# Three tiles of x and most constants requested later, and expert blocks in another order

### What does this kernel compute?

```python
def layer_forward(x, c, gla_state0, dsa_fn, ...):
    sh_a, sc_a, g_a, sh_m, sc_m, g_m = ada_modulation(c, w_ada, b_ada)   # silu(c) @ w_ada + b_ada
    h = modulate(rms_norm(x, norm1_g), sh_a, sc_a)                       # h * (1 + scale) + shift
    gq, gk, gv, glog, gr, dq, dk, dv, iq, ik, iw = project_heads(h, w_in, ...)
    gla_state, go = gla_scan(gla_state0, gq, gk, gv, glog, ...)          # gated linear attention
    mix = concat([gla_output(go, gr, ...), dsa_fn(dq, dk, dv, iq, ik, iw)])  # and sparse attention
    x = x + g_a * (mix @ w_out)
    h2 = modulate(rms_norm(x, norm2_g), sh_m, sc_m)
    return x + g_m * hmoe(h2, ...), ...

def hmoe(h, ...):                          # one of 4 groups, then 2 of its 4 experts, for each token
    for e in range(16):
        a = silu(h @ w_eg[e]) * (h @ w_eu[e])
        out = out + gates[..., e:e+1] * (a @ w_ed[e])
```

### What does the change do?

The constants are split: the identity, the ones and the epsilon (257 columns) come first, the rest behind the key weights. Tiles 6 to 8 of x are requested behind the key weights too. Their squares, scaling, turns and modulation are done between the key projections: turns 6 and 7 behind projection 3, turn 8 behind projection 4, and projection 6 waits for them.

Of the expert blocks, half 1 of the even steps now runs backward from the last block in use, so its first expert is always the last one (15), as half 0 begins with expert 0. The other three streams ascend, their numbers capped below the blocks that the backward stream takes; a capped number repeats a block. The weights of step 0 are requested ahead of the routing result. The rows for the end (`gate_m`, `final_g`) are requested when the logits are done.

```diff
-    block_start = BLK * np.array([STREAM * (2 * (j % 2) + half) + j // 2 for half in range(2) for j in range(STEPS)])
+    block_cap = BLK * np.array([(FAR if half else j // 2) if j % 2 == 0 else STREAM * (1 + half) + j // 2 for half in range(2) for j in range(STEPS)])
+    block_shift = -BLK * np.array([1 + j // 2 if j % 2 == 0 and half == 1 else STREAM + 1 for half in range(2) for j in range(STEPS)])
...
# SyncE's queue
-            sp.dma_start(const[:, :], a["const"]).then_inc(s_const, 16)
+            sp.dma_start(const[:, 0:N_FIRST], a["const"][:, 0:N_FIRST]).then_inc(s_const, 16)
...
             for k in range(KT):
-                load_x(k)
+                if k in (0, 2):
+                    load_x(k // 2)
                 sp.dma_start(ada_ring0[k], w_ada[k][:, 0:ADA_W]).then_inc(s_ada[k] if k < 4 else s_ada_late[k - 4], 16)
             sp.dma_start(w_dsa[:, :, 0:256], w_in[:, :, C_DKV:C_IQ]).then_inc(s_w_dsa, 16)
             sp.dma_start(w_dsa[:, :, 256:W_KEYS], w_in[:, :, C_IK:IN_TOTAL]).then_inc(s_w_dsa, 16)
+            load_x(2)
+            sp.dma_start(const[:, N_FIRST:], a["const"][:, N_FIRST:]).then_inc(s_w_iq, 16)
             sp.dma_start(w_dsa[:, :, W_KEYS:W_KEYS + W_IQ], w_in[:, :, C_IQ:C_IK]).then_inc(s_w_iq, 16)
...
-            sp.wait_ge(s_h2_turned, TILES)
+            sp.wait_ge(s_out_projected, TILES)
+            load_gate_up(0, 1, NE - 1, {})
             sp.wait_ge(s_h2, TILES)
             load_gate_up(0, 0, 0, {})
+            load_down(0, 1, NE - 1, {})
             load_down(0, 0, 0, {})
             sp.wait_ge(s_routed, EXPERTS_KNOWN)
...
-            fetch_gate_up(0)
             sp.wait_ge(s_xs[0], 16)
-            for j in range(STEPS):
+            fetch_gate_up(1)
+            fetch_down(1)
+            fetch_gate_up(2)
+            for j in range(2, STEPS):
...
# GpSimd: moved here from behind the first gathers
+            pool.wait_ge(s_logits, TILES)
+            rep_rows(gate_m, 5, s_tailw)
+            pool.dma_start(final_g, a["final_norm_g"].unsqueeze(0).to_broadcast([P, D])).then_inc(s_tailw, 16)
             pool.wait_ge(s_ids_known, 1)
...
# TensorE
-            for k in range(KT - 1):
+            for k in range(KT):
                 ada_first(k)
-                turn_x_tile(k)
-            ada_first(KT - 1)
-            turn_x_tile(KT - 1)
+                if k < X_FIRST:
+                    turn_x_tile(k)
...
-                for _ in range(n):
-                    pe.matmul(psum[:, 3, :], ident, const[:, 0:512], start=True, stop=True)
+                for _ in range(2 * n):
+                    pe.matmul(psum[:, 3, 0:2 * P], ident, const[:, 0:2 * P], start=True, stop=True)
...
-            turn_x_tile(KT)
             keep_clock(2)
...
+                if i == 3:
+                    pe.wait_ge(s_mod1, 2)
+                    turn_x_tile(6)
+                    turn_x_tile(7)
+                if i == 4:
+                    turn_x_tile(8)
...
# ScalarE, behind the evacuations of projections 0 and 1
+                if i == 0:
+                    own.wait()
+                    square_x(6)
+                    square_x(7)
+                if i == 1:
+                    square_x(8)
+                    scale_x(2)
...
# VectorE, behind the modulation of tiles 0 to 5
+            for i in range(X_FIRST, TILES):
+                scale_rows(i)
+            for i in range(X_FIRST, TILES):
+                keep_x_t(i)
...
+            for k in range(KT):
+                own.did(dve.tensor_scalar(h_t[:, k, at_t], h_t[:, k, at_t], gain1_t[:, k, 0:1], shift1_t[:, k, 0:1], ALU.mult, ALU.add))
...
# VectorE, the block tables, ahead of the operation that finds the experts
+            block_at = own.did(dve.scalar_tensor_tensor(block_col[0:BLOCKS, :], block_cols[:, 1:2], all_ended[0:BLOCKS, :], block_cols[:, 0:1],
+                                                        ALU.add, ALU.min))
+            own.did(dve.scalar_tensor_tensor(block16, K("block_shift"), all_ended, K("block_cap"), ALU.add, ALU.min))
```

More of the change, by code:

```diff
@@ L33 @@
 MOD_DVE = 5
+X_FIRST = 6
+N_FIRST = 2 * P + 1
 H_FIRST = 2
@@ L44 @@
 STREAM = STEPS // 2
-assert BLOCKS == 4 * STREAM
+assert BLOCKS == 4 * STREAM and NE > STREAM
+FAR = 2 * BLOCKS
 SLOTS = BLOCKS * BLK
@@ L75, in constants @@
     same = n[:, None] // DT == n[None, :] // DT
-    block_start = BLK * np.array([STREAM * (2 * (j % 2) + half) + j // 2 for half in range(2) for j in range(STEPS)])
+    block_cap = BLK * np.array([(FAR if half else j // 2) if j % 2 == 0 else STREAM * (1 + half) + j // 2 for half in range(2) for j in range(STEPS)])
+    block_shift = -BLK * np.array([1 + j // 2 if j % 2 == 0 and half == 1 else STREAM + 1 for half in range(2) for j in range(STEPS)])
     parts = {
         "ident": (s == t),
+        "ones": np.ones((P, P)),
+        "eps": np.full((P, 1), EPS),
         "s_le_t": (s <= t),
@@ L81, in constants @@
         "s_lt_t": (s < t),
-        "ones": np.ones((P, P)),
         "samp_rows": np.concatenate([(s == DT * (4 * half + t // 32) + t % DT) for half in range(2)], axis=1),
@@ L89, in constants @@
                                       for of_set in range(2) for half in range(2)], axis=1),
-        "block_start": np.broadcast_to(block_start[None, :], (P, BLOCKS)),
-        "block_col": np.pad(block_start, (0, P - BLOCKS))[:, None],
+        "block_cap": np.broadcast_to(block_cap[None, :], (P, BLOCKS)),
+        "block_shift": np.broadcast_to(block_shift[None, :], (P, BLOCKS)),
+        "block_cols": np.pad(np.stack([block_cap, block_shift], axis=1), ((0, P - BLOCKS), (0, 0))),
         "token_no": (P * np.arange(TILES)[None, :] + s) * (P * np.arange(TILES)[None, :] + s < TOK),
@@ L95, in constants @@
         "low_bits": np.broadcast_to([2.0 ** (LOW_BITS - 1 - i) for i in range(LOW_BITS)], (P, LOW_BITS)),
-        "eps": np.full((P, 1), EPS),
         "one": np.ones((P, 1)),
@@ L280, in hybrid_decoder_step @@
         s_h_t = sem("s_h1_t")
-        s_h_rest = sem("s_h1_rest_t")
+        s_h_act = sem("s_h1_act_t")
+        x_bank = lambda i: (6 if i % 2 == 0 else 0 if i < X_FIRST else 4)
         s_w_dsa = sem("s_w_dsa")
@@ L371, in hybrid_decoder_step @@
         pair_block = at16(R0 + 1300, 2 * TILES)
+        block_col = at(R0 + 1309, 1)
         col9 = at(R0 + 1352, 4, TILES)
@@ L606, in load_x @@
             def load_x(k):
-                if k % 2 == 0 and k // 2 < TILES // 3:
-                    for i in range(3 * (k // 2), 3 * (k // 2) + 3):
-                        sp.dma_start(x_in[i][0:rows(i), :], x_dram(i)).then_inc(s_x[k // 2], 16)
+                for i in range(3 * k, 3 * k + 3):
+                    sp.dma_start(x_in[i][0:rows(i), :], x_dram(i)).then_inc(s_x[k], 16)
             for k in range(KT):
-                load_x(k)
+                if k in (0, 2):
+                    load_x(k // 2)
                 sp.dma_start(ada_ring0[k], w_ada[k][:, 0:ADA_W]).then_inc(s_ada[k] if k < 4 else s_ada_late[k - 4], 16)
@@ L707, in fetch_gate_up @@
                 e, is_new = {}, {}
-                for half in range(1 if j == 0 else 0, 2):
+                for half in range(2):
                     e[half] = sp.value_load(expert_i[0:1, half, j:j + 1], min_val=0, max_val=NE - 1)
@@ L762, in _ @@
             pool.wait_ge(s_evac, job_of["tm_dsa", NT, 0] + 1)
+            pool.wait_ge(s_w_iq, 32)
             own.did(pool.memset(iw_spread[:, :, :], 0.0))
@@ L853, in _ @@
             pool.tensor_copy(place16, K("place_no"))
-            pool.tensor_copy(block16, K("block_start"))
             pool.tensor_copy(token16, K("token_no")).then_inc(s_pool_steps, 1)
@@ L873, in _ @@
                     gather_x(j + GATHERED_BEFORE)
-                if j == 0:
-                    rep_rows(gate_m, 5, s_tailw)
-                    pool.dma_start(final_g, a["final_norm_g"].unsqueeze(0).to_broadcast([P, D])).then_inc(s_tailw, 16)
                 if j >= GATHERED_BEFORE:
@@ L941, in turn_x_tile @@
                 for k in range(KT):
-                    t = pe.transpose(psum[:, (0 if i % 2 else 6) + k // 4, (k % 4) * rows(i):(k % 4 + 1) * rows(i)],
+                    t = pe.transpose(psum[:, x_bank(i) + k // 4, (k % 4) * rows(i):(k % 4 + 1) * rows(i)],
                                      x_in[i][0:rows(i), k * P:(k + 1) * P], ident[0:rows(i), 0:rows(i)])
                 t.then_inc(s_x_turned, 1)
-            for k in range(KT - 1):
+            for k in range(KT):
                 ada_first(k)
-                turn_x_tile(k)
-            ada_first(KT - 1)
-            turn_x_tile(KT - 1)
+                if k < X_FIRST:
+                    turn_x_tile(k)
             def keep_clock(n):
-                for _ in range(n):
-                    pe.matmul(psum[:, 3, :], ident, const[:, 0:512], start=True, stop=True)
+                for _ in range(2 * n):
+                    pe.matmul(psum[:, 3, 0:2 * P], ident, const[:, 0:2 * P], start=True, stop=True)
             pe.wait_ge(s_ada_m, 1)
@@ L972, in project @@
```

(83 more changed lines are left out.)

### Where does the old version spend its time?

How to read it: one execution, slowest core, us unless ns; L and a number is a source line. 1 busy time by engine, 2 the same in 40 slices (tenths; PEclk the granted TensorE clock), 3 DMA queues, 4 the chain that set the end, 5 groups by cost and what they waited for, 6 DMA issues and landing times. The chain is left out here.

```text
span 1137.0 us, 14995 instructions
## 1 busy us (share of the span) xinstructions
PE 1045.4 (92%) x4892; PEld 483.2 (42%) x4892; DVE 603.1 (53%) x1300; ACT 414.2 (36%) x920; POOL 121.9 (11%) x197
## 2 busy tenths in 40 slices
PE   4899989999999998979999999954999999999946
PEld 2464433344555445544444444432433333333312
DVE  2500799999899999676664233353122222222246
ACT  5421853540595533666776011120111111111113
POOL 0302000000000031330000000002011111111042
PEclk9899999999999998899999999975999999999988
DMA  8703516620500041562001122136988583776448
GB/s 336 244 9 96 222 46 255 220 77 0 112 1 1 1 139 34 168 194 47 1 1 38 37 74 75 61 134 232 377 335 339 206 310 129 265 271 243 185 149 345
DMA packets 72565, 170.81 MB, mean 150 GB/s; under 512 B 26567, under 2 KB 43063, under 8 KB 62121
## 3 DMA queue, kind: packets, MB, share of 16 engines
q1 hardware_dynamic: 57996, 122.77, 30.9%
q0 software_dynamic: 14496, 47.12, 11.5%
HBM read 237.18 MB, written 23.91 MB: 230 GB/s over the span
## 5 line engine op out<-in xcount | busy, mean ns | idle before, releaser
L1478 PE MATMUL psum<-mem 128*64 128x512 f32 x768 | 174.4, 608 | 1.6 <-ACT mem L1952 1.1
L1000 PE MATMUL psum<-mem 128*128 128x512 f32 (+1 forms) x384 | 147.8, 541 | 1.4 <-DVE mem L2020 0.8
L1020 PE MATMUL psum<-mem 128*128 128x512 f32 x320 | 140.7, 595 | 0.0
L1390 PE MATMUL psum<-mem 128*128 128x512 f32 x256 | 111.1, 592 | 0.6 <-issue 0.6
L1000 PEld LDWEIGHTS psum<-mem 128*128 128x128 f32 x384 | 71.6, 190 | 69.0 <-issue 58.8
L1478 PEld LDWEIGHTS psum<-mem 128*64 128x64 f32 x768 | 54.2, 140 | 103.8 <-issue 99.7
L1020 PEld LDWEIGHTS psum<-mem 128*128 128x128 f32 x320 | 59.9, 190 | 77.6 <-issue 76.3
L1502 PE MATMUL psum<-mem 128*64 128x512 f32 x384 | 87.6, 598 | 2.4 <-DVE mem L2534 2.4
L2542 DVE TENSOR_TENSOR mem<-psum,mem 128x256 f32<-128x256 f32 x24 | 10.2, 425 | 148.9 <-ACT mem L1960 148.9
L2116 DVE TENSOR_SCALAR_CACHE_REDUCE marks<-mem,top_try_low 128x384 uint16<-128x384 uint16 (+2 forms) x96 | 84.5, 942 | 0.6
L2116 DVE TENSOR_SCALAR_CACHE_REDUCE marks<-mem,top_try 128x384 bf16<-128x384 bf16 (+2 forms) x90 | 79.2, 942 | 0.5
(11 more groups left out here) (398 smaller groups left out, 1369.6 us busy)
## 6 DMA issues: line engine op xcount, KB each, us to landing
mem<-in_w_exp_gate SPq DMA_DIRECT2D x48, 1024.0 KB
mem<-in_w_exp_up SPq DMA_DIRECT2D x48, 1024.0 KB
mem<-in_w_exp_down SPq DMA_DIRECT2D x48, 1024.0 KB
mem<-in_w_ada SPq DMA_DIRECT2D x24, 1024.0 KB, 14.9
y_of_slot<-mem POOLq DMA_DIRECT2D x24, 512.0 KB, 4.0
mem<-in_x_prompt SPq DMA_DIRECT2D x16, 512.0 KB, 5.0
mem<-in_w_in SPq DMA_DIRECT2D x3, 2048.0 KB, 7.6
h_rows<-mem POOLq DMA_DIRECT2D x8, 512.0 KB, 2.9
```

The source lines that it names most:

```text
L1000: mm = pe.matmul(bank[0:rows(i), 0:width], h_t[:, k, cols(i)], w[:, k, 0:width], start=(k == 0), stop=(k == KT - 1))
L1020: mm = pe.matmul(bank[:, 0:n_t], w[:, k, c0:c0 + P], h_t[:, k, t0:t0 + n_t], start=(k == 0), stop=(k == KT - 1))
L1390: mm = pe.matmul(psum[0:r, 2 * (i % 2) + c, :], mix_t[:, k, cols(i)], w_out[:, k, c * 512:(c + 1) * 512], start=(k == 0), stop=(k == KT - 1))
L1478: mm = pe.matmul(psum[half_rows(half), 2 + u, :].rearrange("p (n f) -> p n f", n=2), x_slot_t[:, u, k, half_rows(half)], gate_up_w[2 * u + ...
```

### How fast was the old version?

| | before |
|---|---|
| time, median of 3 | 1136.13 us |
| profiled execution | 1138.7 us, span 1137.0 us |
| TensorE (PE) busy | 1045.4 us, 92% of the span |
| VectorE (DVE), ScalarE (ACT), GpSimd (POOL) busy | 53%, 36%, 11% |
| PE busy and granted clock, 0 to 30 us | 14.30 us, 1.00 |
| 30 to 45 us | 12.96 us, 0.77 |
| 60 to 75 us | 15.00 us, 1.00 |
| 750 to 765 us | 5.76 us, 0.53 |
| 765 to 780 us | 4.24 us, 0.50 |
| 780 to 800 us | 15.48 us, 0.70 |
| 800 to 1000 us | 199.55 us, 0.99 |
| longest waits of PE for DMA | 15.0 us for rows of `y_of_slot`, 8.0 us for rows of `h_rows`, 7.4 us for `w_ada` |

### Did it help?

Faster: a run takes 0.69% less time than it did.

The kernel with the change took 1131.63 us (median of 6 runs, 1130.16 to 1133.16); the kernel before, beside it, 1136.54 us (1135.29 to 1140.26). The ratio is 0.9931 with a 95% interval of 0.991 to 0.9952. On a second chip, where the kernel before took 1138.85 us, the changed one took 1131.88 us, a ratio of 0.994 (0.9921 to 0.9959). The ratio is an estimate over all the runs and not the quotient of the two medians, which is 0.9957 on the first chip (4.9 us) and 0.9939 on the second (7.0 us). So the gain is 0.4 to 0.7%, 5 to 8 us.

The account below looks back on a forecast made before the run. The prediction took DMA to bound the first 46 us, then TensorE nearly without a gap until routing, and TensorE the 24 expert steps; 1136.1 - 1.6 (front) - 2.8 (expert stage) = 1131.7 us, range 1128 to 1135.5.

Parts of the forecast that it names:

- same: Whole kernel: the outcome between faster (chance 0.35) and slower (0.08), given chance 0.57.
- The first projection starts near 41.7 us, 4.8 us sooner: Front: fewer bytes ahead of the fifth modulation weight (4.0 us) and two turns fewer start it near 41.7, not 46.5 us.
- The three turns give back 2.9 us, tile 6 may wait 0.3 us: Key projections: moved turns cost TensorE 1.09 + 1.09 + about 0.7 us; tile 6 may wait for VectorE's late modulation.
- The front nets 1.6 us: Front: 4.8 us sooner, less 2.9 us of turns and 0.3 us of waiting, leaves 1.6 us.
- The gather lands 2.8 us sooner: Expert stage: without step 0's weights beside it, the first gather lands near 780.6 instead of 783.4 us.
- The 0.45 us wait for step 1's weights should go: Expert stage: TensorE's 0.45 us wait for the weights of step 1 disappears.
- Two more VectorE operations cost 0.4 us: Expert stage: two added VectorE operations before the block table cost 0.4 us.
- Slower, if TensorE stays at half clock in the front: Front: fewer turns between weights leave TensorE at half clock; two projections take 9 us longer, 1140.7 us; slower had chance 0.08.

### Why was the prediction right in its time, and which terms were wrong?

The forecast was 1131.7 us from 1136.1 us, by 1.6 us from the front and 2.8 us from the expert stage. Measured were 1131.63 us from 1136.54 us, and 1131.88 us from 1138.85 us on a second chip, ratios of 0.9931 and 0.994. The time is met, and "same", the outcome that was given the best chance (0.57), fits a change of under 1%. That it is met to 0.1 us is partly luck: against 4.4 us forecast, the gain was 4.9 and 7.0 us by the medians and 7.8 and 6.8 us by the ratios. The gain was put too small, and most of what was missing is in the expert stage.

**The main cause.** The expert half of the change alone (the order of the blocks, step 0's weights and the rows for the end requested early) measured 0.9949 (0.9934 to 0.9964) of the kernel before, 5.8 us; the front half alone (constants and three tiles of x later) 0.999 (0.9978 to 1.0001), 1.1 us. Their product is the 0.994 of both. The first gather of rows for the experts used to run beside 2 MB of step 0's weights: TensorE waited 8.03, 8.06 and 8.13 us for it in the three kernels that do so, and 5.20, 5.28, 5.81 and 6.00 us in four executions with the weights in place beforehand. Put back behind the routing result they raised the wait to 7.02 us, in an otherwise changed kernel. Without these weights beside it the gather came 2.0 to 2.8 us sooner. The first two steps behind it were 1.7 us shorter in the mean, and two added operations of VectorE cost 0.3 us; together 3.4 to 4.2 us. What makes up the rest of the 5.8 us is open; the interval (4.1 to 7.5 us) does not ask for more than 4.1 us.

The Trainium skill, page "DMA: Bandwidth & Descriptors", section "Queues, rings and completion order", says that each DMA engine takes the queues it has work for in turn, a packet at a time. The traces agree in that the gather's wait goes with the weights in flight beside it (8.03 to 8.13 us with 2 MB requested 1.1 us ahead, 7.02 us with them 2.7 us ahead, 5.20 to 6.00 us with none); no run here shows the turns themselves.

**"The first projection starts near 41.7 us, 4.8 us sooner": right in size, its parts less so.** It came at 41.57 us, 4.94 us sooner, in the profiled execution; in the five executions with the whole front half it came at 40.22 to 41.72 us. The last modulation product came 5.6 to 5.9 us sooner in all five (40.70 us before, 34.79 to 35.05 us). Where it ran at 2.4 GHz (1.06 and 1.07 us) the projection followed at 40.22 and 40.52 us. Where it took 1.59 to 1.76 us the projection followed at 41.57 to 41.72 us, and `keep_clock` (matmuls that only keep TensorE busy) took 3.62 us, against 1.98 us before, with a granted clock of 0.50 from 38 to 40 us. In the profiled execution the projection came directly behind `keep_clock`, while VectorE's part of the first modulated tiles was ready at 40.75 us:

```profile
39.05 1.70 DVE L2061 TENSOR_SCALAR mem<-mem,gain_t,shift_t 128x256 f32<-128x256 f32 x5
```

The forecast took 4.0 us from the bytes (1.2 us of it from the constants: 0.52 MB over 420 GB/s) and 0.8 us from two turns. Splitting the constants alone gave 2.23 us: the first modulation product, which waits for the first 1 MB of weights, came at 12.38 us with only the constants split, and at 14.36 us before. The constants travel early, at a lower rate: from 3 to 7.5 us the DMA moved 232 to 274 GB/s in the kernel before, and by an estimate 0.52 MB at that rate take 1.9 to 2.2 us. The three tiles of x (288 rows of 4 KB are 1.18 MB, not 1.15) and the turns then gave 2.6 to 4.1 us (44.28 us against 41.72 and 40.22 us), where 3.6 us were forecast.

**"The three turns give back 2.9 us, tile 6 may wait 0.3 us": right in kind, a little large.** The lead fell from 4.94 to 2.42 us, 2.5 us, over the two places where the turns now stand; projection 6 did not wait.

**"The front nets 1.6 us": consistent, not sharply measured.** In the traces 2.0 to 3.7 us were left at 124 us in five executions with the whole front half. In the time it is 1.1 us, with an interval from 0 to 2.5 us. Where the difference goes was not settled: between 450 and 505 us, where nothing is changed, the same instructions ran at either clock (granted 0.50 from 470 to 475 us before and 0.69 after; 1.00 from 500 to 505 us before and 0.73 after), and the lead of the profiled execution went from 1.91 to 5.08 and to 1.64 us.

**"The gather lands 2.8 us sooner": right, at the upper end.** From issue to first turn it was 7.53 us before and 4.70 us after, 2.83 us; over the four executions with step 0's weights in place beforehand it was 4.70 to 5.49 us, 2.0 to 2.8 us less.

**"The 0.45 us wait for step 1's weights should go": the wait went, the size was wrong. This is the term that was most mis-sized.** The wait did go. The likely reason is that `gate_m` and `final_g`, about 1 MB, no longer travel beside those weights: with them put back it was 1.28 us, and in four executions with them early there was none. But 0.45 us was one execution's. With the expert stage of before it was 2.26 us in another (only the constants changed), and none showed in a third (the front half alone). The first two steps together took 24.84 to 28.62 us in four executions with the rows late and 24.64 to 25.48 us in four with them early; the means differ by 1.7 us, where the sum had 0.45 us. Part of that spread is the clock's: the 32 records of step 1's products took 8.69 to 9.96 us in the three executions with a wait, and without one 7.09 us in two and 8.46 to 8.62 us in three. So the clock fell without a wait too, and that the wait makes it fall is not shown.

**"Two more VectorE operations cost 0.4 us": about right.** They stand between two operations that started 0.09 us apart before and 0.41 us apart after, 0.32 us more. From the first matmul of the routing to the issue of the gather it was 11.10 us in all five executions with them, and 10.78, 10.79 and 11.01 us in three without. Against the one trace of the kernel before (11.01 us) alone, most of the cost does not show.

**"Slower, if TensorE stays at half clock in the front": did not happen.** The first 32 records of the projections took 9.03 us, against 8.96 us before.

### What carries over to other kernels?

A wait that ends on a transfer can be shortened by taking away what else is in the queues at that moment: a guess that is always right (here the last block's expert) lets 3 MB leave that moment, and 1 MB for the end of the kernel can be requested earlier, when nobody waits. A wait read from one trace is one draw; look at the same wait in every trace at hand before it goes into a sum, or into a judgement of one. Work moved out of a DMA-bound stretch into one where TensorE has no slack came back here nearly at its full length (2.5 of 2.9 us), so it pays only where the bytes saved ahead cost more than that.

### What did the runs show of the hardware?

The same 32 records of gate and up products took between 7.09 and 9.96 us in the first two steps, by the clock granted: 9.91 us at step 0 and 7.09 us at step 1 in one execution of the changed kernel, 9.12 and 8.62 us in another (granted clock from 794 to 802 us: 1.00 in the one, 0.77 to 0.80 in the other). The last `down` of the stage, behind a wait of 2.4 us for VectorE, took 3.65 us in one execution of the changed kernel and 5.35 us in the other; over all eight traces it is 3.65 us in three and 5.16 to 5.35 us in five. Such swings of 1 to 3 us between executions are as large as the gain of the front half, whose time is known no better than 0 to 2.5 us.
